# Windowed attention of a hybrid encoder layer: the heads as one stream over the tiles, and a bias table written with 16 rows a head in place of 128

## The chip, the cores and the metric

The kernel runs on one core of one Trainium2 chip. The metric is the time of one execution on the device in microseconds (us), from the first to the last instruction of the core and the little that lies around them. Most executions of one kernel agree within 0.3%. The engines are named as in the profile: PE is TensorE (matmuls and transposes; PEld its weight loads), DVE is VectorE, ACT is ScalarE, POOL is GpSimd, SP is SyncE, which here issues nearly all transfers (SPq is its queue). All five run their own instruction list in order and wait for each other on semaphores.

## The reference, cut to what matters

The layer has an attention part and a recurrent part (RG-LRU) that share one input projection, then an output projection and a mixture of experts. Sequence 2048, width 1024, 8 query heads of 64 in 2 key groups, window 128.

```python
q = rmsnorm(q, q_gain) * (HEAD_DIM ** -0.5)
k = rmsnorm(k, k_gain)
# per block of 128 queries: 3 neighbouring blocks of 128 keys
s = einsum('bnqkgd,bnskd->bnkgqs', qb, kw)
bias = rel_bias[t5_bucket(rel)]                 # rel = key - query, one row of values per head
s = where(valid, s + bias, NEG_INF)             # |rel| <= 128, inside the sequence
m = maximum(max(s, -1), sink)
p = exp(s - m)
denom = sum(p, -1) + exp(sink - m)
o = einsum('bnkgqs,bnskd->bnqkgd', p / denom, vw)
h_f = associative_scan(a[0], u[0]);  h_b = associative_scan(a[1], u[1], reverse=True)
lru = (h_f + h_b) * gelu(gr)
mixed = concatenate([rmsnorm(attn, g_attn), rmsnorm(lru, g_lru)], -1)
x = x + mixed @ w_out
# then rmsnorm, routing to 2 of 32 experts, SwiGLU experts, sum into x
```

## The kernel before

The kernel has four stages. The first (about 0 to 380 us) normalises x, transposes it tile by tile (16 tiles of 128 rows), and runs the recurrent branch's projections, convolution, gates and forward scan in 8 groups of 256 rows. The second (about 380 to 850 us) is the one whose code the change touches most: attention and the backward scan. Then comes the output projection and the routing, and from about 870 us on everything up to the experts' end. All matmuls of the projections are made of three, from a high and a low part of each operand.

**Start of stage one.** SP issues the loads and stores in one list. Behind the weights stand: the write of `scr["bias"]` (L407), which copies the table's 8 rows of 512 values (`bias_row`, on 8 partitions) 128 times each into a scratch tensor in HBM; the broadcasts of the attention gain and the sink; `store_h(0)`, `store_h(1)`; then, in the first step, `store_h(2)` and `load_x(4)`. ACT squares each x tile when it lands (`square_x`, L566) and goes on in order. Much later (L449) one transfer reads the scratch tensor with a row pitch of 511, so that each of the 128 partitions sees the row shifted by one; that is the bias of all heads, `bias`, 128 x 8 x 384.

**Attention.** `attention_schedule` (L340) calls each engine's `tile_step` for t = 0 to 17. In step t the engines project tile t (q and k/v), and attend with the queries of tile b = t - 2 (`edge` is b where the step is written out at the ends, and None in the hardware loop, which holds two steps of the pattern, odd and even). Per head i: PE makes the scores (L1329) into one of two PSUM buffers `S_ps`; DVE adds the bias and takes the minimum with the negated sink in one instruction (L1108, with the row's extreme into `neg_max`); ACT takes the exponential (L784) from `s_buf` into `p_buf`, two buffers each; PE transposes the probabilities (`probs_T`, L1245) into the single buffer `PT_ps`; DVE (even heads, L1055) or ACT (odd heads, L741) copies them to `pT_buf`; PE multiplies by the values (`probs_v`, L1255) into `O_ps`. In PE's list the transposes of head i - 1 and the products of head i - 2 stand behind the scores of head i, with two chunks of the q projection or four of the k/v projection between. At a tile's end the lists are run dry: q and k are normalised and transposed (`transpose_qk`, L1295 and L1296), copied (`copy_qT` L1018, `copy_kT` L707), the last heads finished, and then denominators, division, norm of the output row (L1141 to L1154) follow on DVE, ACT and POOL before the next tile's first reduction on DVE.

**The backward recurrence** is spread over the same steps: ACT's decays, tanh and square in odd steps, and a square root with two table loads (`root`, L617) in head 1 of even steps; DVE's scan in even steps; the low and high parts of the result in odd steps.

## Time and profile before

| | |
|---|---|
| three runs | 2039.99, 2041.21, 2044.94 us, median 2041.21 |
| profiled execution | 2042.21 us, its span 2040.6 us |
| PE busy | 1785.5 us, 87% |
| PE weight loads busy | 1550.1 us, 76% |
| DVE busy | 1122.6 us, 55% |
| ACT busy | 1075.4 us, 53% |
| POOL busy | 333.0 us, 16% |
| TensorE clock granted, mean | 0.939 |

The share of busy time is an average over four stages with different limits. Further down, the strip of 40 slices (51 us each) shows where PE is not busy, and its clock row says how much of full speed the chip granted: 9 is full, 5 is half. A row of the timeline gives start, length, engine, line, operation, tiles and count; in brackets stands how long the engine had sat idle and who released it.

### The profile page before, as it was taken

How to read it: one execution, taken by the hardware profiler on the slowest of the kernel's cores; microseconds unless marked ns; L12 is line 12 of the kernel's file. 1: busy time of each engine (PE TensorE's matmuls, PEld its weight loads, DVE VectorE, ACT ScalarE, POOL GpSimd, SP SyncE). 2: the span in 40 equal slices, each digit the busy share in tenths (PEclk: the TensorE clock that was granted, in tenths of full speed). 3: DMA queues.
4: the chain of work that ended last, by engine and by line, in shares of the span. 5: the costliest groups of instructions: out<-in, count | busy, mean ns of one | idle time of the engine just before them, and what ended most of it. 6: DMA issues, size and time to landing. Idle time of an engine off the chain costs nothing. (4 is left out here: it accounts for less than half of the span.)

```text
span 2040.6 us, 32518 instructions
## 1 busy us (share of the span) xinstructions
PE 1785.5 (87%) x10567; PEld 1550.1 (76%) x10568; DVE 1122.6 (55%) x1816; ACT 1075.4 (53%) x1704; POOL 333.0 (16%) x432
## 2 busy tenths in 40 slices
PE   6298998779888888689994499999999999999997
PEld 5288897567777776578883388888888888888886
DVE  3153555565666565433345276688875848556452
ACT  3155766654545455311111286688865858556462
POOL 1000000101110110200005322222222222222221
PEclk9598998899989998799996699999999999999999
DMA  7443343442323221365554588799996969757651
GB/s 219 129 145 131 128 162 138 169 151 93 123 103 103 96 102 59 121 212 191 185 195 128 189 297 282 263 360 368 365 344 213 348 216 323 262 177 258 210 171 35
DMA packets 173363, 396.26 MB, mean 194 GB/s; under 512 B 17848, under 2 KB 43920, under 8 KB 173296
## 3 DMA queue, kind: packets, MB, share of 16 engines
q1 hardware_dynamic: 156232, 352.64, 49.1%
q0 software_dynamic: 16960, 42.92, 8.5%
q8 instruction: 31, 0.51, 0.1%
q14 instruction: 20, 0.16, 0.0%
q10 hardware_dynamic: 120, 0.03, 0.0%
HBM read 309.49 MB, written 95.73 MB: 199 GB/s over the span
## 5 line engine op out<-in xcount | busy, mean ns | idle before, releaser
L2154 DVE TENSOR_TENSOR ring_w_lo<-ring_raw,ring_w_hi 128x1024 fp32r<-128x1024 f32 x380 | 444.7, 1219 | 120.8 <-ACT ring_w_hi L2104 120.8
L2104 ACT CAST ring_w_hi<-ring_raw 128x1024 fp32r<-128x1024 f32 x372 | 370.9, 1048 | 0.0
L2222 PE MATMUL moe_U_ps<-ring_w_hi,moe_x_hi 128*128 128x256 f32 x752 | 215.0, 286 | 0.0
L2226 PE MATMUL moe_U_ps<-ring_w_hi,moe_x_lo 128*128 128x256 f32 x752 | 211.6, 281 | 0.0
L2225 PE MATMUL moe_U_ps<-ring_w_lo,moe_x_hi 128*128 128x256 f32 x752 | 211.1, 281 | 0.0
L1209 PE MATMUL J_ps<-h_area,w_hi 128*128 128x256 f32 x512 | 155.3, 303 | 47.6 <-DVE h_area L819 40.1
L2222 PE MATMUL moe_G_ps<-ring_w_hi,moe_x_hi 128*128 128x512 f32 x376 | 149.7, 398 | 2.5 <-DVE moe_x_lo L2159 2.5
L2222 PE MATMUL moe_Y_ps<-ring_w_hi,moe_h_hi 128*128 128x512 f32 x376 | 151.7, 404 | 0.0
L2225 PE MATMUL moe_G_ps<-ring_w_lo,moe_x_hi 128*128 128x512 f32 x376 | 149.5, 397 | 0.0
L2226 PE MATMUL moe_G_ps<-ring_w_hi,moe_x_lo 128*128 128x512 f32 x376 | 149.5, 397 | 0.0
L2226 PE MATMUL moe_Y_ps<-ring_w_hi,moe_h_lo 128*128 128x512 f32 x376 | 149.4, 397 | 0.0
L2225 PE MATMUL moe_Y_ps<-ring_w_lo,moe_h_hi 128*128 128x512 f32 x376 | 148.7, 395 | 0.0
L784 ACT ACTIVATE att_buf<-att_buf,neg_max 128x384 f32<-128x384 f32 (+1 forms) x128 | 76.8, 600 | 135.4 <-DVE neg_max L1108 134.6
L1210 PE MATMUL J_ps<-h_area,w_hi 128*128 128x256 f32 x512 | 147.3, 288 | 0.0
L2225 PEld LDWEIGHTS moe_U_ps<-ring_w_lo,moe_x_hi 128*128 128x128 f32 x752 | 141.6, 188 | 2.3
L2222 PEld LDWEIGHTS moe_U_ps<-ring_w_hi,moe_x_hi 128*128 128x128 f32 x752 | 141.6, 188 | 2.0
L2226 PEld LDWEIGHTS moe_U_ps<-ring_w_hi,moe_x_lo 128*128 128x128 f32 x752 | 141.5, 188 | 0.0
L1209 PEld LDWEIGHTS J_ps<-h_area,w_hi 128*128 128x128 f32 x512 | 100.2, 196 | 53.7 <-DVE h_area L819 42.0
L2113 ACT CAST moe_h_hi<-moe_H_ps 128x256 fp32r<-128x256 f32 x94 | 35.1, 374 | 182.5 <-PE moe_H_ps L2244 182.5
L1108 DVE CUSTOM_DVE_ANT_0 att_buf<-S_ps,bias,neg_sink 128x384 f32<-128x384 f32 (+1 forms) x128 | 76.1, 597 | 92.2 <-PE S_ps L1329 90.4
L1329 PE MATMUL S_ps<-kT,qT 128*128 (+2 forms) x256 | 116.2, 540 | 2.6 <-DVE qT L1018 2.5
L2044 POOL DMA_INDIRECT out<-moe_y_row,moe_add_row x49 | 80.3, 1638 | 218.9 <-ACT moe_y_row L2137 213.7
(311 smaller groups left out, 4105.9 us busy)
## 6 DMA issues: line engine op xcount, KB each, us to landing
ring_raw<-in_w_gate SPq DMA_DIRECT2D x64, 1024.0 KB, 7.9
ring_raw<-in_w_up SPq DMA_DIRECT2D x64, 1024.0 KB, 7.8
ring_raw<-in_w_down SPq DMA_DIRECT2D x64, 1024.0 KB, 10.1
x_in<-in_x SPq DMA_DIRECT2D x16, 512.0 KB, 5.4
s_h_hi<-h_area SPq DMA_DIRECT2D x16, 512.0 KB, 2.7
s_h_lo<-h_area SPq DMA_DIRECT2D x16, 512.0 KB, 4.0
h_area<-s_h_hi SPq DMA_DIRECT2D x16, 512.0 KB, 4.5
h_area<-s_h_lo SPq DMA_DIRECT2D x16, 512.0 KB, 5.7
```

What stands on the lines that cost most here:

```text
L784: nc.scalar.activation(p_buf[i % 2][:, c0:c1], s_buf[i % 2][:, c0:c1], ACT.Exp, bias=neg_max[:, i:i + 1], scale=-1.0, accum_out=exp_sum[:, ...
L1108: nc.vector.tensor_tensor_reduce(out=s_buf[i % 2][:, c0:c1], in0=S_ps[i % 2][:, c0:c1], in1=bias[:, i, c0:c1], scale=1.0, scalar=neg_sink[ ...
L1209: nc.tensor.matmul(branch_ps[jj], w_hi[:, c, cols], hi, start=c == 0, stop=False)
L1210: nc.tensor.matmul(branch_ps[jj], w_hi[:, c, cols], lo, start=False, stop=False)
L1329: nc.tensor.matmul(S_ps[i % 2][:, c0:c1], qT[par][:, i, :], kT[:, bass.ds(k0 + c0, c1 - c0)], start=True, stop=True).then_inc(scores_done, 1)
L2044: nc.gpsimd.indirect_dma_start(out=out, out_offset=bass.IndirectOffsetOnAxis(ap=add_row[1][:, 2:3], axis=0), in_=y_row[:, :], in_offset=No ...
L2104: nc.scalar.copy(w_hi[:, n, :], raw[:, n, :]).then_inc(w_hi_ready, 1)
L2113: nc.scalar.copy(h_hi[:, 2 * half:2 * half + 2, :], H_ps[half]).then_inc(h_hi_ready, 1)
L2154: nc.vector.tensor_tensor(w_lo[:, n, :], raw[:, n, :], w_hi[:, n, :], ALU.subtract).then_inc(w_ready, 1)
L2222: leading = nc.tensor.matmul(out, hi, w_hi[:, slot, cols], start=first, stop=False)
L2225: nc.tensor.matmul(out, hi, w_lo[:, slot, cols], start=False, stop=False)
L2226: return nc.tensor.matmul(out, lo, w_hi[:, slot, cols], start=False, stop=last)
```

## The change

Four things are changed.

1. The bias table is written 16 times a head instead of 128 (a scratch tensor of 8 x 16 x 512 values), and read back in 8 transfers of 16 partitions.
2. PE's list of a head now holds the transposes of head i - 2 and the products of head i - 3, and at a tile's border these are the last heads of the tile before: the lists are no longer run dry (`lagged`). `neg_max` and `exp_sum` are doubled.
3. The exponential is taken in place; there are four buffers instead of two and two, and DVE's reduction waits for the transposes of head i - 4.
4. Within a step the k/v projection comes first (chunks at heads 0 to 2, `KV_AT`), the q projection after it (heads 2 to 6, `Q_AT`); the scaling and transposing of q is done in the step after; denominators, division and norm of a tile are done in heads 1 to 6 of the next; the parts of the backward recurrence move to other heads. Three steps more are written out ahead of the loop, which goes round five times instead of six.

```diff
+SPREAD = 16
-        neg_max = sb("neg_max", [P, HEADS])
-        exp_sum = sb("exp_sum", [P, HEADS])
+        neg_max = [sb(f"neg_max{i}", [P, HEADS]) for i in range(2)]
+        exp_sum = [sb(f"exp_sum{i}", [P, HEADS]) for i in range(2)]
-        s_buf = [att_buf[:, i, :] for i in range(2)]
-        p_buf = [att_buf[:, 2 + i, :] for i in range(2)]
+        p_buf = [att_buf[:, i, :] for i in range(4)]
...
-            for t in range(3):
+            for t in range(5):
...
+        def lagged(b, i, n, edge):
+
+            if i >= n:
+                return b, i - n, edge
+            return b - 1, i - n + HEADS, edge if edge is None else edge - 1
...
-            sp.dma_start(scr["bias"], bias_row[:, None, :].to_broadcast([HEADS, P, RELS])).then_inc(bias_spread, 16)
+            sp.dma_start(scr["bias"], bias_row[:, None, :].to_broadcast([HEADS, SPREAD, RELS])).then_inc(bias_spread, 16)
...
-            shifted = bass.AP(scr["bias"].tensor, P - 1, [[RELS - 1, P], [P * RELS, HEADS], [1, KEYS]])
-            sp.dma_start(bias[:, :, :], shifted).then_inc(bias_loaded, 16)
+            for p in range(0, P, SPREAD):
+                shifted = bass.AP(scr["bias"].tensor, P - 1 - p, [[RELS - 1, SPREAD], [SPREAD * RELS, HEADS], [1, KEYS]])
+                sp.dma_start(bias[p:p + SPREAD, :, :], shifted).then_inc(bias_loaded, 16)
...
 # ACT, each step
+                for i in range(HEADS):
+                    if i == 4 and earlier(edge, 1):
+                        square_o(b - 1)
+                    if i == 7 and proj:
+                        square_q(t)
+                        copy_kT(t)
+                    wait(act, neg_ready, 8 * b + i + 1)
+                    nc.scalar.activation(p_buf[i % 4][:, c0:c1], p_buf[i % 4][:, c0:c1], ACT.Exp,
+                                         bias=neg_max[par][:, i:i + 1], scale=-1.0,
+                                         accum_out=exp_sum[par][:, i:i + 1]).then_inc(probs_ready, 1)
+                    if i % 2 == 1 and (i > 1 or earlier(edge, 1)):
+                        pT_copy(*lagged(b, i, 2, edge))
+                    if i == 3 and proj:
+                        square_k(t)
+                    if i == 7 and earlier(edge, 1):
+                        high_a(b - 1)
...
+                    elif i == 1 and second:
+                        root(NGRP + s.half - 1)
...
+                    if third and i == 6:
+                        wait(act, sq_mm, s.half)
+                        nc.scalar.activation(sq, h_b[:, :, :], ACT.Square).then_inc(squared, 1)
+                    if first and i == 6:
                         square_a()
...
 # DVE, each step
                 for i in range(HEADS):
+                    if i == 3 and prev:
+                        divide_o(b - 1)
                     wait(dve, scores_done, 8 * b + i + 1)
-                    wait_apart(dve, probs_ready, 8 * b + i - 1, scores_passed)
+                    wait_apart(dve, pT_done, 8 * b + i - 3, scores_passed)
...
+                    if i % 2 == 0 and (i > 0 or prev):
+                        pT_copy(*lagged(b, i, 2, edge))
+                    if i == 0 and prev2:
+                        low_a(b - 2)
+                    if i == 1 and prev:
+                        denominators(b - 1, 1 - par)
+                    if i == 1 and prev_q:
+                        scale_q(t - 1)
+                    if i == 3 and prev_q:
+                        copy_qT(t - 1, 1 - par)
+                    if i == 4 and prev:
+                        mean_o(b - 1)
                     if i == 4 and proj:
+                        sum_k(t)
+                    if i == 5 and proj:
+                        scale_k(t)
+                    if i == 5 and prev:
+                        norm_o(b - 1)
+                    if i == 7 and proj:
                         sum_q(t)
...
 # PE, each step
+            KV_AT = (0, 3, 6, 8, 8, 8, 8, 8, 8)
+            Q_AT = (0, 0, 0, 1, 3, 5, 7, 8, 8)
...
+                    if i >= 2 or prev:
+                        probs_T(*lagged(b, i, 2, edge))
+                    if proj and KV_AT[i + 1] > KV_AT[i]:
+                        project_kv(KV_AT[i], KV_AT[i + 1])
+                    if i == 2 and prev_q:
+                        transpose_q(t - 1, b)
+                    if proj and Q_AT[i + 1] > Q_AT[i]:
+                        project_q(Q_AT[i], Q_AT[i + 1])
+                    if i == 1 and fourth:
+                        wait(pe, kT_ready, t if edge != NT - 2 else NT)
+                        sum_squares(s.half - 2)
+                    if i == 6 and prev:
+                        transpose_a(b - 1)
+                    if i == 6 and proj:
+                        transpose_k(t, s.half)
+                    if i >= 3 or prev:
+                        probs_v(*lagged(b, i, 3, edge))
```

PE's list before, at the end of a tile in the hardware loop: the last head's scores, the products of heads 5 to 7, and the transposes of q and k between them.

```order
L1329 MATMUL S_ps<-kT,qT 128x384
L81 REGISTER_ALU
L1245 MATMUL J_ps<-ident,att_buf 128x128 x3
L1255 MATMUL J_ps<-x_in,att_buf 128x64 x3
L81 REGISTER_ALU
L1295 MATMUL T_ps<-ident,q_row 128x128 x4
L1296 MATMUL T_ps<-ident,k_row 128x128
L81 REGISTER_ALU
L1245 MATMUL J_ps<-ident,att_buf 128x128 x3
L1255 MATMUL J_ps<-x_in,att_buf 128x64 x6
```

The same place after, from the transposes of the output row and of k in head 6 to the first scores of the next tile (L1428 are the scores, L1340 the transposes of probabilities, L1351 the products with the values).

```order
L1333 MATMUL T_ps<-ident,k_row 128x128
L1351 MATMUL J_ps<-x_in,att_buf 128x64 x3
L82 REGISTER_ALU
L1428 MATMUL S_ps<-kT,qT 128x384
L1340 MATMUL J_ps<-ident,att_buf 128x128 x3
L1351 MATMUL J_ps<-x_in,att_buf 128x64 x2
L1351 ISA
L1351 MATMUL J_ps<-x_in,att_buf 128x64
L82 ISA x2
L1428 ISA
L1428 MATMUL S_ps<-kT,qT 128x384
```

Head 7 is now three short pieces without a projection, and the next tile's scores follow it directly.

DVE's list before, at the end of a tile: the copies of q, then denominators, division and norm, one behind the other.

```order
L1018 TENSOR_SCALAR qT<-T_ps,q_scale 64x512 x2
L1141 TENSOR_TENSOR sink_dif<-sink,neg_max 128x8
L1143 TENSOR_TENSOR denom<-exp_sum,sink_exp 128x8
L1145 RECIPROCAL rdenom<-denom 128x8
L1149 TENSOR_TENSOR o_row<-J_ps,rdenom 128x512
L94 TENSOR_SCALAR o_scale<-o_sum 128x1
L1154 SCALAR_TENSOR_TENSOR o_row<-o_row,o_scale,attn_gain 128x512
```

DVE's list after, at the same place: the sum for q and the sink's difference, then the reduction of the next tile's head 0 (L1181), a copy of transposed probabilities (L1106) and the low part of an output two tiles back (L1099).

```order
L1033 TENSOR_REDUCE q_sum<-q_sq 128x8
L1036 TENSOR_SCALAR q_rstd<-q_sum 128x8
L1111 TENSOR_TENSOR sink_dif<-sink,neg_max 128x8
L82 ISA
L82 REGISTER_ALU
L1181 ISA att_buf,neg_max<-S_ps,bias,neg_sink 128x384
L1181 ISA neg_max 128x1
L82 ISA
L82 REGISTER_ALU
L1106 COPY att_buf<-J_ps 128x384
L1099 TENSOR_TENSOR a_lo<-T_ps,a_hi 128x512
```

The five small steps of the output row have gone from this place into heads 1 to 5 of the next tile.

## Rows read from the trace of the kernel before

**Rows 1.** The page's strip of 40 slices, 51 us each: PE busy and its clock.
```profile
PE   6298998779888888689994499999999999999997
PEclk9598998899989998799996699999999999999999
```
**Rows 2.** Stages: window, length, busy PE, PEld, DVE, ACT, POOL, clock, DMA share, GB/s.
```profile
394.00:849.00 455.00, 393.02 (x2278) 322.55 (x2278) 270.42 (x657) 234.75 (x576) 49.04 (x44) 0.91 0.31 106
870.00:2041.00 1171.00, 1083.82 (x6211) 941.99 (x6209) 668.25 (x811) 624.87 (x766) 252.55 (x339) 0.96 0.73 243
```
**Rows 3.** Timeline of SP's queue, 31 to 77 us (start, length of the issue).
```profile
31.82 0.86 SPq L407 DMA_DIRECT2D s_bias<-u_t  x1
32.73 14.62 SPq L408 DMA_DIRECT2D attn_gain<-in_out_norm_attn  x1
...
76.29 1.03 SPq L372 DMA_DIRECT2D x_in<-in_x  x1
```
**Rows 4.** Transfers from 30 to 100 us in 40 slices of 1.75 us.
```profile
GB/s 358 402 323 100 50 49 50 50 50 49 126 50 58 52 50 164 85 51 200 49 106 144 50 185 66 145 344 365 293 213 190 68 0 0 0 0 131 396 283 94
```
**Rows 5.** Timeline, 37 to 94 us: DVE, ACT and PE around the long wait.
```profile
37.14 1.22 DVE L819 TENSOR_TENSOR h_area<-T_ps,h_area 128x1024 fp32r<-128x1024 f32 x1 [5.33 <-ACT h_area L575]
85.90 1.06 ACT L566 ACTIVATE junk<-x_in 128x1024 bf16<-128x1024 f32 x1 [43.54 <-DMA x_in<-in_x]
93.44 0.58 PE L1209 MATMUL J_ps<-h_area,w_hi 128*128 128x256 f32 x1 [39.49 <-DVE h_area L819]
```
**Rows 6.** The load of the bias: issue (L449) and its time to landing.
```profile
L449 SPq DMA_DIRECT2D bias<-s_bias x1: 389/389/389, 342.1 to 342.1; - x1
DMA to landing us min/median/max: 8.5/8.5/8.5
```
**Rows 7.** Whom PE waited for in the attention stage: total, times, longest.
```profile
PE J_ps L1245 <- ACT att_buf L784: 32.4, 20, 8.0
PE J_ps L1245 <- ACT att_buf L741: 16.0, 15, 2.1
```
**Rows 8.** PE's timeline in two steps of the loop, 570 to 612 us.
```profile
573.84 0.87 PE L1245 MATMUL J_ps<-ident,att_buf 128*128 128x128 f32 x3 [2.36 <-ACT att_buf L784]
575.68 1.59 PE L1329 MATMUL S_ps<-kT,qT 128*128 x2
...
582.60 0.86 PE L1329 MATMUL S_ps<-kT,qT 128*128 x2
...
585.66 0.86 PE L1329 MATMUL S_ps<-kT,qT 128*128 x2
586.36 0.49 PE L1245 MATMUL J_ps<-ident,att_buf 128*128 128x128 f32 x3
586.69 0.78 PE L1255 MATMUL J_ps<-x_in,att_buf 128*128 x6
587.30 0.86 PE L1329 MATMUL S_ps<-kT,qT 128*128 x2
...
601.66 0.81 PE L1329 MATMUL S_ps<-kT,qT 128*128 x2
...
604.65 0.86 PE L1329 MATMUL S_ps<-kT,qT 128*128 x2
...
609.79 1.90 PE L1304 MATMUL T_ps<-ones,x_pad 128*128 128x64 f32 x16
```
**Rows 9.** Groups by line, attention stage: ACT's exponential, DVE's reduction, ACT's copy.
```profile
L784 ACT ACTIVATE att_buf<-att_buf,neg_max 128x384 f32<-128x384 f32 (+1 forms) x128 | 76.8, 600 | 135.4 <-DVE neg_max L1108 134.6
L1108 DVE CUSTOM_DVE_ANT_0 att_buf<-S_ps,bias,neg_sink 128x384 f32<-128x384 f32 (+1 forms) x128 | 76.1, 597 | 92.2 <-PE S_ps L1329 90.4 <-issue 1.2
L741 ACT COPY att_buf<-J_ps 128x384 f32<-128x384 f32 (+1 forms) x64 | 29.3, 457 | 21.1 <-PE J_ps L1245 20.9
```
**Rows 10.** PE's scores: first of step 3, first of step 16, last of step 17.
```profile
414.68 0.91 PE L1329 MATMUL S_ps<-kT,qT 128*128 x2
...
795.57 1.51 PE L1329 MATMUL S_ps<-kT,qT 128*128 128x384 f32 x4
...
840.06 0.71 PE L1329 MATMUL S_ps<-kT,qT 128*128 128x256 f32 x2
```

523 lines of the change are left out of this document (272 added, 251 removed).

## The prediction, made before the changed kernel was run

> **What bounds the kernel now.** I read the page's strip of slices first. PE is the engine to keep busy: 9 tenths from slice 21 on, but 2 tenths in the second slice (51 to 102 us) and 7 to 8 in slices 8 to 16, where attention runs; the clock row is at 5 or 8 to 9 there [rows 1]. The stages say the same: attention lasts 455 us with PE busy 393.0, DVE 270.4, ACT 234.8 and a clock of 0.91, while the stage from 870 us on has PE busy 1083.8 of 1171 [rows 2]. The change doesn't touch that last stage, so 1171 us stand. Two things are open: the hole at 54 to 93 us and the attention stage.
>
> **The hole.** The timeline shows PE idle for 39.49 us up to 93.44, released by DVE, and ahead of it ACT idle for 43.54 us up to 85.90, released by a load of x [rows 5]. That load was issued at 76.29, behind the write of the bias table (31.82) and a broadcast whose issue alone took 14.62 us [rows 3]: SP could not issue because its queue was full. The reader should see in the transfer row that from the fourth slice on (35 us) the rate falls to 50 GB/s, and comes back to 344 in the 27th (75.5 us) [rows 4]. The write is 8 x 128 x 2 KB = 2.1 MB; at 50 GB/s it takes 42 us, and that is how long the low rate lasts.
>
> **Attention.** PE's waits in this stage are nearly all at the transposes of probabilities: 32.4 us for ACT's exponential, 16.0 us for ACT's copy [rows 7]; and after a wait of 2.36 us its next scores take 1.59 us instead of 0.86, the lower of the two clock levels (1.2 against 2.4 GHz) [rows 8]. So this stage is a chain of PE, DVE, ACT and PE, with PE's own work close under it. From the first scores of step 3 to the first of step 16 the trace has 795.57 - 414.68 = 380.9 us for 13 steps, 29.3 each [rows 10].
>
> **The change part by part.**
>
> *The table's write.* 128 packets instead of 1024, 0.26 MB: at the same 50 GB/s 5 us instead of 42. What then holds the load of x? The SP list has `store_h(2)` ahead of it, which waits for DVE's h at 37.14 + 1.22 = 38.4 [rows 5]; its two issues and the load's follow by 40. In the queue there stand ahead: the table until about 41, six stores of 512 KB, and the load itself, 3.7 MB; at 344 to 365 GB/s [rows 4] that is 10 to 11 us, so the load lands at about 52 and ACT goes on 34 us earlier than at 85.90. From there to PE's restart everything is as now (93.44 - 85.90 = 7.5 us): PE restarts at 59.5. It has work until 93.44 - 39.49 = 53.95, so a hole of 5.5 us stays, and the gain is 34. Bounds: 39.5 if the load lands so early that PE never waits; 27 if the stores ahead move at the 200 GB/s that rows 4 show while they mix (3.7 MB in 18.5 us). I take 34, nearest to the dense row.
>
> *The bias load* becomes eight issues at 0.39 us [rows 6], 2.7 us more on SP at 342 us, behind which stand stores and `load_h(2)`. It landed after 8.5 us; eight pieces of 16 partitions could be slower, at worst the 50 GB/s above, 31 us for 1.6 MB, ending at 376. DVE wants it at 394: nothing, either way.
>
> *The heads' order.* I price a step by what PE must do at full clock. A head without projection is 587.30 - 585.66 = 1.64 us (0.70 scores, 0.33 transposes, 0.61 products); with two chunks of q it is 604.65 - 601.66 = 2.99, so 1.35 more; with four chunks of k/v 585.66 - 582.60 = 3.06, so 1.42 more [rows 8]. A step: 8 x 1.64 + 4 x 1.35 + 2 x 1.42 = 21.4; nine transposes of q, k and output at 0.33 / 3 = 1.0; the sums of squares, 1.90 every second step, 0.95 less its overlap: together 23.3. DVE needs 270.4 / 16 = 16.9 a step and ACT 14.7 [rows 2], both under it, unless their lists make PE wait. From the start of a head's scores to the end of its exponential there are 0.86 + 0.60 + 0.08 + 0.60 + 0.19 [rows 8, 9] and handoffs, some 2.5 us. PE wanted the result one head later, and now wants it two heads later, 5.4 to 6.7 us behind the scores where projections stand between. So the wait for the exponential goes, also the one behind the square root with its two table loads in even steps, which costs ACT about 3.7 us.
>
> What is late next is the tile's border, where head 7 has no projection. PE's transposes for head 6 stand 1.64 + 0.65 us behind the scores of head 7, but need ACT's copy for head 5 (one buffer), and ACT has in its head 7 the square of q, the copy of kT, the exponential and then that copy (0.46 [rows 9]). The exponential can't end before 2.5 us, the copy not before 2.95: PE waits 0.7. In odd steps two squares of 1.05 us stand ahead of this on ACT and the wait is 1.4, partly for kT at the next tile's first scores. Mean 1.05. That gives 24.3 a step; for handoffs that I can't see I add 0.7: **25.0**. Over 13 steps 325, 56 less than 380.9. Bounds: 23.3 (78 less), and 27 (30 less), halfway to the present pace.
>
> *Waits added.* DVE's reduction of head i now waits for transposes of head i - 4, two heads old on PE: nothing. The division in head 3 stands ahead of that head's reduction and waits for the last products of the tile before, made on PE in head 2: 0.7 us later reduction, with 2 us to spare. On SP the load of the next h stands behind a store that waits for DVE's head 6 of odd steps; it is needed a whole step later.
>
> *The ends.* In step 2 both wait for DVE's forward scan until 394 and then run a little faster: 2 us (bounds 0 and 4). Steps 16 and 17 have no projection; now 840.06 - 795.57 = 44.5 us [rows 10]. They are bound by DVE's 17.8 and 14.4 us of work, by copies on alternate engines, and the low clock: I take 19.5 and 15, 10 less (bounds 4 and 14). The drain behind the last scores gets a sum of squares and more small steps: 1.5 us more.
>
> *Sum* against the profiled execution, 2042.2 us (span 2040.6 and 1.6 around it; 1.0 over the median of the three runs): 34 + 56 + 2 + 10 - 1.5 = 100.5 less, **1941.7**; as a median **1941**.
>
> **Rivals.**
>
> *A. The attention stage stays a chain.* Brief waits recur in each head, the clock falls once a tile as now, and a step takes 28 us: 13 x 1.3 = 17, ends 5. With 34 that gives 1985. For it: three engines in order, with little slack at the border, and one buffer `PT_ps`. Against: rows 7 name mainly the wait that gets a head more. Chance 0.17.
>
> *B. The load of x stays late.* Another thing fills the queue (the broadcast, whose issue of 14.62 us [rows 3] I put down to the table; the six stores), ACT restarts at about 70 and the gain is 16. Then 1959. Against: the low rate begins and ends with the table's volume. Chance 0.13.
>
> *C. The table's write isn't what is slow:* it costs the same whatever its rows, and only attention gains: 1975. The rate at exactly 2.1 MB speaks against it. Chance 0.04.
>
> *D. Slower: the clock.* PE's list is now broken every head into pieces that wait on fresh semaphores, three of them behind each other without projection at the border. If the clock stays at its lower level for a share s of the step's work, a step costs 25 + 23.3 s. Now it is 0.91 on average in this stage [rows 2]. The other gains are 34 + 10, so the kernel gets slower from (380.9 + 44) / 13 = 32.7 us a step, s = 0.33; at s = 0.4, 34.3 a step, 2062. Against: from 582.60 to 587.30 PE goes through groups of all three kinds with no wait and at full clock [rows 8], and the change makes such stretches longer. Chance 0.03.
>
> The Trainium skill has a rule that speaks for D ("TensorE: Matmul & The Clock Gate", A second HAM failure mode: psum-queue depth-cycling): a PE that idles very briefly between groups of matmuls often enough falls back to the low clock again and again, though no single gap is long. By the rule the waits of 0.7 to 1.4 us at each border would do it. The trace shows the lower level behind the wait of 2.36 us and the full one where there is none [rows 8], and nothing between; so I hold it possible, not likely.
>
> **How the numbers follow.** Forecast 0.63, with its own range from 1920 (39.5 + 66 + 14 + 2) to 1968 (31 + 39 + 4); A 0.17, B 0.13, C 0.04, D 0.03. The range that should hold 8 in 10 takes in B and most between it and A: 1922 to 1980. A measurement of this kernel can tell 0.3% (6 us) from no change. All but D lie more than 50 us below the present time: faster 0.96, same 0.01, slower 0.03.
>
> **What would show it.** ACT's wait for x of 43.54 us should be about 10, and PE's hole about 5 instead of 39; the low transfer rate should last some 5 us. The waits for the exponential in attention should fall from 32.4 to under 8, and the distance of the first scores of steps 3 and 16 from 381 to 325. The clock of the stage should rise from 0.91 to 0.97 or more. I am wrong if PE's waits go over to the copies (a step of 28), if ACT restarts after 60 us, or if the clock in attention falls.

## The result, and the profile after

The changed kernel takes 1918.2 us (median of four runs, 1917.4 to 1920.8) against 2040.6 us before (2035.7 to 2044.9): the ratio is 0.9403, 95% interval 0.9379 to 0.9426. The forecast was 1941 with a range of 1922 to 1980: the sign and the two places of the gain were right, the size was 22 us short, and the time lies outside the range. The profiled execution took 1920.8 us, span 1919.2.

Where the gain comes in, as places that both traces have, with the forecast of the prediction's sum at the same place:

| place on PE | before | after | gained | forecast |
|---|---|---|---|---|
| resumes after the hole [rows 5] | 93.44 | 56.36 | 37.1 | 34 |
| first scores of step 2 | 381.81 | 347.32 | 34.5 | 34 |
| first scores of step 3 [rows 10] | 414.68 | 375.88 | 38.8 | 36 |
| first scores of step 16 [rows 10] | 795.57 | 689.98 | 105.6 | 92 |
| last scores [rows 10] | 840.06 | 722.55 | 117.5 | 102 |
| first product of the output projection | 857.74 | 742.62 | 115.1 | 100.5 |
| first transposes of the experts | 1147.58 | 1027.11 | 120.5 | 100.5 |
| end of the span | 2040.6 | 1919.2 | 121.4 | 100.5 |

The strip of the page after, to be held against [rows 1]:

```profile
PE   6988997799999986999935999999999999999997
PEclk9999998899999998999967999999999999999998
```

The second slice is full. Of the dip over slices 8 to 17 there are left slices 7 and 8 (the wait of step 2) and 15 and 16 (the drain and PE's wait of 9.52 us for the first operand of the output projection). SP's queue after, from the table's write to the load of x (start, length of the issue), is the counterpart of [rows 3]:

```profile
31.87 0.86 SPq L419 DMA_DIRECT2D s_bias<-u_t  x1
32.78 0.41 SPq L420 DMA_DIRECT2D attn_gain<-in_out_norm_attn  x1
...
33.77 3.92 SPq L389 DMA_DIRECT2D s_h_hi<-h_area  x1
...
42.81 1.20 SPq L384 DMA_DIRECT2D x_in<-in_x  x1
```

The broadcast that took 14.62 us to issue takes 0.41. The transfer rate from 30 to 100 us in 40 slices of 1.75 us, against [rows 4], and ACT and PE at the hole, against [rows 5]:

```profile
GB/s 369 399 371 136 170 409 407 412 391 321 94 9 0 0 0 206 372 314 12 5 0 0 147 377 229 384 70 0 0 0 0 103 398 314 94 110 337 152 0 0
```

```profile
48.82 1.06 ACT L592 ACTIVATE junk<-x_in 128x1024 bf16<-128x1024 f32 x1 [7.62 <-DMA x_in<-in_x]
56.36 0.58 PE L1299 MATMUL J_ps<-h_area,w_hi 128*128 128x256 f32 x1 [3.52 <-DVE h_area L868]
```

The low rate lasts two slices, 3.5 us (136 and 170 GB/s), and the stores behind it run at 391 to 412 GB/s. ACT's wait for x fell from 43.54 to 7.62 us and PE's hole from 39.49 to 3.52.

The loop of the attention stage is taken here from the first scores of step 3 to the first of step 16. (The changed kernel writes out steps 3 and 4, two steps more than the kernel before and not three.) In the windows view (busy time and count of PE, PEld, DVE, ACT, POOL, then clock, DMA share, GB/s), first of the kernel before, then of the kernel after:

```profile
414.70:795.50 380.80, 338.34 (x1997) 278.63 (x1997) 229.61 (x550) 196.11 (x480) 43.20 (x39) 0.93 0.31 106
```

```profile
375.90:690.00 314.10, 307.71 (x1974) 256.96 (x1974) 223.81 (x550) 189.94 (x480) 42.75 (x39) 0.99 0.38 127
```

PE was idle for 380.8 - 338.3 = 42.5 us and is now for 6.4; and nearly the same instructions keep it busy for 307.7 instead of 338.3 us. So of 66.7 us, 36.1 are waits and 30.6 are busy time. Most of the busy time is the clock, but not all of it. The clock's records in these traces have 51.2 us at the lower level before and 3.4 us after, and time at half the clock is half lost: an estimate of 25.6 us against 1.7, so some 24 of the 30.6. The other 7 us of busy time no run here explains. PE's waits in these windows, before and after (total, times, longest):

```profile
PE J_ps L1245 <- ACT att_buf L784: 19.1, 14, 2.4
PE J_ps L1245 <- ACT att_buf L741: 14.3, 13, 2.1
PE T_ps L1295 <- issue: 4.7, 13, 0.5
```

```profile
PE S_ps L1428 <- issue: 5.8, 8, 1.6
PE J_ps L1340 <- ACT att_buf L760: 2.1, 6, 0.5
```

The wait for the exponential is gone, and the one for the copy nearly. The row "issue" is new: PE stands for up to 1.6 us ahead of scores.

### The profile page after: what moved, and what is told of

It reads as the page before. It is cut to its first block and busy times, and to the rows that moved or that the text cites. A ratio compares the mean times of both kernels' runs of the same rounds, so it can differ in the third digit from the quotient of the medians.

```text
span 1919.2 us, 32338 instructions
## 1 busy us (share of the span) xinstructions
PE 1745.1 (91%) x10567; PEld 1522.3 (79%) x10568; DVE 1115.9 (58%) x1816; ACT 1068.2 (56%) x1704; POOL 334.1 (17%) x432
## 5 line engine op out<-in xcount | busy, mean ns | idle before, releaser
L1181 DVE CUSTOM_DVE_ANT_0 att_buf<-S_ps,bias,neg_sink 128x384 f32<-128x384 f32 (+1 forms) x128 | 76.7, 600 | 84.4 <-PE S_ps L1428 81.3
L1428 PE MATMUL S_ps<-kT,qT 128*128 (+2 forms) x256 | 108.2, 504 | 18.4 <-DVE neg_max L1181 9.6
```

The costliest lines, as they stand in the source:

```text
L1181: nc.vector.tensor_tensor_reduce(out=p_buf[i % 4][:, c0:c1], in0=S_ps[i % 2][:, c0:c1], in1=bias[:, i, c0:c1], scale=1.0, scalar=neg_sink[ ...
L1428: nc.tensor.matmul(S_ps[i % 2][:, c0:c1], qT[par][:, i, :], kT[:, bass.ds(k0 + c0, c1 - c0)], start=True, stop=True).then_inc(scores_done, 1)
```

## The experiments

All kernels of a group ran on one chip together with runs of the kernel before (medians of 2041 to 2048 us by chip), so ratios to it are compared. Where a few us count, the traces are compared by the places of the table above: the 13 steps of the loop repeat within 0.1 us from trace to trace of the same attention code.

### Each part alone

*Table alone*: the kernel before with

```diff
-to_broadcast([HEADS, P, RELS])
+to_broadcast([HEADS, SPREAD, RELS])     # SPREAD = 16, eight loads
```

> The kernel before with the bias table of 16 rows and its eight loads alone; the attention is that of before. Theory (the two parts add): TensorE restarts at about 56.4 us as in the changed kernel instead of 93.44, first scores of step 3 come at about 378 to 380 us instead of 414.7, and from there on everything runs as before, so the time is 2041 - 35 = 2006 us (range 2002 to 2009). Rival 1 (the 121 us are not a sum: the early restart is given back by the chain of the attention, or at its first wait): the lead is 37 us at the restart and under 25 us at the end, 2016 us or more. Rival 2 (the table part is what carries the 6 us that the output projection and the stage after it lost without being touched): the lead is 35 us at the first scores and 41 us at the end, 2000 us.

Ratio 0.9789 (0.9759 to 0.9820). PE resumes at 57.57 us, first scores at 348.61 (33.2 us earlier), and the loop takes 380.9 us with clock 0.93, as before. The lead is kept, and the 13 steps are those of before to 0.1 us; so rival 1's chain doesn't give it back. The end of this trace is only 29.3 us earlier, for a reason that comes below (its wait for the experts' rows is 40.3 us against 36.1). It is the slowest of the four runs, though, and the ratio is 43 us (37 to 49) of 2041, more than the trace's 33: by the time alone rival 2 can't be told from the theory.

*Stream alone*: the changed kernel with

```diff
-SPREAD = 16
+SPREAD = 128
```

> The changed kernel with the table written 128 times, so the attention stream alone. Theory: TensorE restarts at about 93.4 us, the 13 middle steps are 24.2 us each as in the changed kernel, and the time is 1918 + 35 = 1953 us (range 1950 to 1957). The step length does not depend on the table. Rival 1 (part of the step's 24.2 us came from the state in which the earlier restart left the clock or the stores): a step takes over 24.6 us and the time is 1960 us or more. Rival 2 (the 6 us lost after the attention belong to the stream, by the stores and the order in which they leave): the distance from the first mix product to the end is 1178 to 1180 us as in the changed kernel (1176.6) and not 1183 as before; Rival 3 (they belong to the table's earlier start): that distance is 1183 us.

Ratio 0.9591 (0.9564 to 0.9618). PE resumes at 95.22, the loop takes 314.1 us, 24.16 a step, as in the changed kernel. The loop doesn't depend on the table, and within the intervals the parts add: 2.1% and 4.1% alone, 6.0% together. On this chip the median is 1964.7 us, above the theory's range, because the kernel before is slower there as well; by the ratio it is 1958, at the end of that range. The distance from the first mix product to the end is 1185.3 us, longer than before (1182.8), and 1186.5 with the early table alone. So neither part shortened it in its own trace, as rivals 2 and 3 would have it; each is one trace of a stage that scatters by more than the 6 us in question, as will be seen.

### Why a step fell from 29.3 to 24.2 us

The prediction said: because PE wants the exponential two heads behind the scores instead of one. The variant takes that back, with the copies and the division of a tile moved one head along with it:

```diff
-                        probs_T(*lagged(b, i, 2, edge))
+                        probs_T(*lagged(b, i, 1, edge))
-                        probs_v(*lagged(b, i, 3, edge))
+                        probs_v(*lagged(b, i, 2, edge))
```

> The changed kernel with the turn of the probabilities one head behind the scores instead of two, and the product with v two behind instead of three; the stream still runs over the borders of the tiles and the buffers stay four. Theory A (the distance is what removed the waits: the largest, maximum to exp to turn, takes longer than one head's products of about 2.3 us): TensorE waits for the exp at each of 8 heads again; before, that wait was 2.36 us at a head that had the same distance, less what of it was the drain at a border; a step is 24.2 + 8 x 0.3 to 8 x 0.6 = 26.6 to 29 us, and the time is 1918 + 14 x 2.4 to 14 x 4.8 = 1952 to 1985 us. Theory B (that the stream isn't run dry at a tile's border is what counts): a step stays within 0.5 us of 24.2 and the time is under 1926 us.

Ratio 0.9404 (0.9378 to 0.9430), loop 316.2 us, 24.32 a step. Theory A, the prediction's own reason, falls: the second head of distance is worth 2.1 us over 13 steps. Theory B's number holds (24.32 us a step, 1925.5 us); whether its reason is the whole one is asked further down. The next three ran together with the changed kernel again.

> The changed kernel again, unaltered, so that the variants stand beside it on one chip and in one set of rounds. Landmarks expected as in its first trace: first scores of step 3 at 375.9 us, of step 16 at 690.0, pair of steps 48.4, ratio to the kernel before 0.940. What is open: of the 6.3 us that came after the attention, in a stage that the change doesn't touch, which wait repeats. In the first trace the waits there were 36.1 to 34.7 (rows of x for the experts), 11.9 to 10.9 (late_both), 11.6 to 10.5 (mix_alo) and 4.9 to 2.8 (mix_w_lo); in the four variants since, the first was 36.4 to 40.3. Theory: they vary by run, and this run puts the distance from the first mix product to the first expert transposes anywhere in 284 to 294. Rival: it is 284.5 again, a property of the change.

Ratio 0.9414 (0.9400 to 0.9428), loop 314.1 us. From first mix product to first expert transposes 284.1 us, near the 284.5 of its first trace and as this run's rival had it; but the other traces show below that it is no property of the change.

*The root ahead of the exponential*, with one head of distance and with two:

```diff
-                    elif i == 1 and second:
+                    elif i == 0 and second:
                         root(NGRP + s.half - 1)
```

> The kernel with the distance of one head (turn one behind, products two behind), and with ScalarE's square root of the decays (two table loads, about 3.7 us) ahead of the exponential of head 1 in even steps, as the kernel before had it, instead of behind it. Theory A (with one head of distance the wait hung on where ScalarE's other work stood, and the changed kernel moved it behind): the wait of 2.4 us comes back once in a pair of steps, with the lower clock behind it; a pair takes 48.6 + 2.4 + 1 = 52 us and the time is 1925 + 6.5 x 3.4 = 1947 us. Theory B (the place of that work is of no account, the waits came from the drain at the border): a pair stays at 48.6 within 0.5 and the time at 1925 within 3.

> The changed kernel (distance of two heads) with the same move of the square root ahead of the exponential of head 1. Theory A' (this is what the second head of distance is for: it covers 3.7 us of ScalarE's work): no wait for an exponential, a pair within 0.5 us of 48.4, the time within 3 us of the changed kernel. Rival (the root is longer than what two heads give, since the exponential before it, its copy and the root are one after the other): PE waits 1 us or more once a pair, 49.5 to 50 us, and 7 to 10 us more in all.

Ratios 0.9415 (0.9400 to 0.9429) and 0.9404 (0.9386 to 0.9422), loops 316.3 and 314.1 us: nothing, either way. Theory A of the first falls, and the rival of the second. The trace of the first shows what stands beside the root on ACT (first fence) while PE works (second):

```profile
546.41 1.28 ACT L643 ACT_TABLE_LOAD   x1
547.71 1.15 ACT L643 ACTIVATE u_t<-u_t,tiny 128x1024 f32<-128x1024 f32 x1
548.88 1.28 ACT L809 ACT_TABLE_LOAD   x1
550.17 0.62 ACT L809 ACTIVATE att_buf<-att_buf,neg_max 128x384 f32<-128x384 f32 x1
```

```profile
548.32 1.89 PE L1361 MATMUL T_ps<-ones,x_pad 128*128 128x64 f32 x16
550.05 0.83 PE L1350 MATMUL J_ps<-x_in,att_buf 128*128 x6
...
551.42 0.49 PE L1339 MATMUL J_ps<-ident,att_buf 128*128 128x128 f32 x3
```

The exponential ends at 550.8 and PE wants it at 551.42: in that head PE has the sums of squares, which the change moved there from head 4, and products with the values and of k/v. In the kernel before PE waited 2.36 us for the same root [rows 8].

*Every tile run dry at its end*, with one head of distance:

```diff
+                probs_T(b, 7, edge)      # at the end of the tile's own step
+                probs_v(b, 6, edge)
+                probs_v(b, 7, edge)
```

> The kernel with the distance of one head, and with every tile run dry at its end: the turn of head 7 and the products of heads 6 and 7 stand at the end of the tile's own step, and ScalarE's copy for head 7 there too, ahead of the exponential of the sinks. Everything else, four buffers and the places of ScalarE's and VectorE's other work, as in the changed kernel. Theory (the border is a term of its own): behind the scores of head 7 PE waits for reduction and exponential, 2.0 to 2.5 us less 0.6 of products, and for the copy, 0.5 us, in every step; 2 to 2.4 us a step and the lower clock behind it, 0.5 to 1: a pair takes 48.6 + 5 to 7 = 53.5 to 55.5 us and the time is 1925 + 14 x 2.5 to 14 x 3.5 = 1960 to 1974 us. Rival (the kernel before waited 1.85 and 0.46 us there, so the border is worth 2.3 us a pair and no more, since projections cover the rest): 51 us a pair, 1942.

Ratio 0.9550 (0.9535 to 0.9564), loop 335.3 us: 19.1 us more than with one head of distance alone, 51.6 a pair, between theory (53.5 to 55.5) and rival (51) and nearer the rival. Only a third of it is waiting. The windows view of the loop of this kernel, and two stretches of it:

```profile
380.30:715.60 335.30, 321.37 (x1984) 265.63 (x1983) 220.09 (x548) 192.34 (x481) 42.92 (x40) 0.97 0.35 118
```

```profile
500.00:507.00 7.00, 5.58 (x41) 4.64 (x40) 4.71 (x13) 5.47 (x12) 0.31 (x1) 1.00 0.44 149
507.00:514.00 7.00, 7.00 (x29) 5.68 (x28) 2.36 (x4) 1.31 (x5) 1.33 (x1) 0.53 0.56 197
```

PE's idle time rose from 7.8 to 13.9 us, its busy time from 308.4 to 321.4. In the first stretch PE waits once, 1.42 us up to 506.59, for the exponential; in the next it is busy throughout, at a clock of 0.53 instead of 1.00. The clock's records have 21.2 us of this loop at the lower level, against 3.4 with one head of distance alone: by estimate 9 of the 13 us of busy time. There are five waits of 1.42 us in this loop, and the lower level came soon after three of them.

*Projections in fewer heads*, in the changed kernel and in the drained one:

```diff
-            KV_AT = (0, 3, 6, 8, 8, 8, 8, 8, 8)
-            Q_AT = (0, 0, 0, 1, 3, 5, 7, 8, 8)
+            KV_AT = (0, 4, 8, 8, 8, 8, 8, 8, 8)
+            Q_AT = (0, 0, 0, 2, 4, 6, 8, 8, 8)
```

> The changed kernel (distance of two heads, stream over the border) with TensorE's projections put into fewer heads: k/v in heads 0 and 1 (4 chunks each) and q in heads 2 to 5 (2 each), none in heads 6 and 7, as many empty heads as in the kernel before; in the changed kernel they stand in heads 0 to 6. Theory P (what makes the waits go is mostly that TensorE has projections to do in nearly each head, which cover maximum and exponential): heads 6, 7 and the next head 0 run at the pace of the chain; with a distance of two heads PE waits 0.5 to 1 us more at the border, a pair takes 49.5 to 51 us against 48.4, and the time is 1921 + 7 to 17 = 1928 to 1938 us. Theory L (with two heads of distance the place of the projections is free): a pair within 0.4 us of 48.4, the time within 3 us of 1921.

Ratio 0.9444 (0.9420 to 0.9468), loop 321.3 us, 49.4 a pair: theory P, at its low end, 7.2 us for the loop.

```profile
375.10:696.40 321.30, 306.28 (x1974) 255.97 (x1974) 224.29 (x550) 190.06 (x480) 42.77 (x39) 1.00 0.37 124
```

The clock stays at 1.00 in it, with five waits of 1.41 or 1.42 us and shorter ones of 0.9 between.

> The drained kernel (distance of one head, every tile run dry at its end, a step 25.79 us) with the projections in heads 0 to 5 only, as above. Two things are then undone at once. Theory P: heads 6 and 7 and the drain have nothing beside them; 1.85 us of wait at head 7's or 6's turn come back and the lower clock behind them: a pair goes from 51.6 to 54 to 56 us, the time to 1949 + 6.5 x 2.5 to 4.5 = 1965 to 1978 us. Rival: the drain had cost all there is to lose at that place, and the pair stays within 1 us of 51.6, the time under 1956.

Ratio 0.9584 (0.9556 to 0.9611), loop 342.4 us, 52.7 a pair: 7.1 us more than drained alone; less than the theory's 54 to 56 and at the edge of what the rival allowed (52.6).

*Root and sums of squares in their old places too*:

```diff
-                    if i == 1 and fourth:
+                    if i == 4 and fourth:
                         ...
                         sum_squares(s.half - 2)
```

> The same with ScalarE's square root ahead of head 1's exponential and TensorE's sums of squares in head 4 of even steps instead of head 1, as the kernel before had both. What is left of the changed kernel's attention are the four buffers with the exponential in place, and smaller orders. The root alone moved had cost nothing (a pair 48.64 against 48.66), and its trace shows why: the exponential of head 1 ended 0.7 us before TensorE wanted it, and in that head stand 1.9 us of sums of squares and 1.1 of products. Theory: with both away PE waits 2 to 2.5 us there, and the pair comes within 1 us of the kernel before (57.4): 3 us more than with projections bunched and tiles drained, the time 1985 to 2000 us. Rival (buffers are a part of their own): it stays under 55.5 us a pair.

Ratio 0.9639 (0.9596 to 0.9682), loop 348.4 us. The two places together cost 6.0 us here, where the root alone had cost nothing; which of the two it is was not split. The rival holds (53.6 a pair; the kernel before takes 58.6, and not 57.4 as these expectations have it), and 32.5 us of the 66.8 are still not undone.

*The buffers*, once in the changed kernel and once as one part alone in the kernel before:

```diff
-p_buf[i % 4]
+p_buf[i % 2]
```

> The changed kernel with two buffers for a head's scores and probabilities instead of four; VectorE's reduction of head i then waits for the turn of head i - 2, which with a distance of two heads stands right behind the scores of head i. Theory: the reduction starts 0.3 to 0.5 us later in each head, which TensorE feels only where a head has no projection or VectorE is late at a border: a step 24.2 to 25 us, 1921 + 0 to 10. Rival (the reduction is now tied to the turn, which waits for the exponential of two heads ago and so for ScalarE's root of 3.7 us): each wait for ScalarE goes on to the next maximum, 25 to 27 us a step, 1931 to 1960.

Ratio 0.9465 (0.9439 to 0.9492), loop 318.3 us (+4.2), 24.5 a step, and steps 16 and 17 another 4.9 us. The step is the theory's; the time is at or beyond the end of its range (1935 us, or 1932 by the ratio, against at most 1931), since the last two steps cost as much as the loop.

> The kernel before with four buffers, exponential in place, and nothing else: the exponential no longer waits for a turn, the reduction waits for the turn of four heads ago. Theory (buffers are no part of their own while each tile runs dry): a pair of steps stays within 1 us of 57.4 and the time within 6 us of the kernel before. Rival (they are the open 33 us): 52.5 us a pair, 33 us less, ratio 0.984.

Ratio 0.9995 (0.9984 to 1.0006), loop 381.2 us: nothing. In these two kernels four buffers are worth something to the stream and nothing to the tiles run dry.

*The tile's epilogue in one go*, on top of all that was undone:

```diff
                 sink_part(b, par)
+                denominators(b, par)
+                divide_o(b)
+                mean_o(b)
+                norm_o(b)
```

(and ScalarE's square, GpSimd's root between them)

> The last of the undone series (distance one, drained, projections in heads 0 to 5, root and sums of squares as before: 26.8 us a step, 348.4 over 13) with the tile's epilogue in one go at its end as well: VectorE's denominators, division, mean and norm, ScalarE's square of the output and GpSimd's root between them, instead of in heads 1 to 5 of the next tile. VectorE then stands at the border until ScalarE and GpSimd have answered, and the first reduction of the next tile waits for it. Theory: 2 to 3 us a step more, 29 to 29.8 us, that is the kernel before (29.3), and a time of 1971 + 14 x 2.2 to 14 x 3 = 2002 to 2013 us. Rival (projections of heads 0 and 1 cover it): under 1 us a step, under 1985 us.

Ratio 0.9761 (0.9738 to 0.9784), loop 375.7 us, 28.9 a step: 27.3 us more, the largest piece, 2.1 us a step and so the theory's low end (the time, 1998 us, is 4 under its range); the rival falls. DVE's timeline at a border of this kernel, with its waits:

```profile
525.62 0.17 DVE L1112 TENSOR_TENSOR denom<-exp_sum,sink_exp 128x8 f32<-128x8 f32 x1 [1.47 <-ACT sink_exp L844]
...
527.51 0.69 DVE L1120 TENSOR_TENSOR o_row<-J_ps,rdenom 128x512 f32<-128x512 f32 x1 [1.49 <-PE J_ps L1339]
528.99 0.15 DVE L1126 TENSOR_SCALAR o_scale<-o_sum 128x1 f32<-128x1 f32 x1 [0.79 <-ACT junk L764]
529.82 0.75 DVE L1130 SCALAR_TENSOR_TENSOR o_row<-o_row,o_scale,attn_gain 128x512 f32<-128x512 f32 x1 [0.67 <-POOL o_scale L102]
530.49 0.61 DVE L1176 CUSTOM_DVE_ANT_0 att_buf<-S_ps,bias,neg_sink 128x384 f32<-128x384 f32 x1
```

DVE asks ACT, PE, ACT and POOL one after the other, 4.4 us of waiting in 6.4 us, and only then comes the first maximum of the next tile (530.49, waiting for nothing: its scores had been there). PE feels it as a wait for the exponential, 23.2 us in the loop without this edit and 42.8 with it:

```profile
PE J_ps L1339 <- ACT att_buf L809: 23.2, 17, 2.0
```

```profile
PE J_ps L1328 <- ACT att_buf L806: 42.8, 29, 2.0
```

The kernel before has the same order at its border, but shorter waits in it, 1.7 us with the one of 0.27 ahead of the denominators:

```profile
565.90 0.15 DVE L94 TENSOR_SCALAR o_scale<-o_sum 128x1 f32<-128x1 f32 x1 [0.79 <-ACT junk L796]
566.73 0.75 DVE L1154 SCALAR_TENSOR_TENSOR o_row<-o_row,o_scale,attn_gain 128x512 f32<-128x512 f32 x1 [0.67 <-POOL o_scale L101]
567.40 0.61 DVE L1108 CUSTOM_DVE_ANT_0 att_buf<-S_ps,bias,neg_sink 128x384 f32<-128x384 f32 x1
```

So the 27.3 us are what the epilogue costs in this kernel; what it cost in the kernel before, beside the other parts, was not measured by itself.

The series in one table (loop of 13 steps):

| undone, one on top of the other | loop us | added | PE idle | clock |
|---|---|---|---|---|
| nothing (changed kernel) | 314.1 | | 6.4 | 0.99 |
| second head of distance | 316.2 | 2.1 | 7.8 | 0.99 |
| stream over the border | 335.3 | 19.1 | 13.9 | 0.97 |
| projections in heads 0 to 6 | 342.4 | 7.1 | 18.4 | 0.96 |
| places of root and sums | 348.4 | 6.0 | 24.2 | 0.96 |
| epilogue within the next tile | 375.7 | 27.3 | 43.1 | 0.95 |
| kernel before | 380.9 | 5.2 | 42.5 | 0.93 |

Each number holds for this order of undoing, and the parts need not be independent. The last 5.2 us (buffers and small orders together) were not split.

### The table's write

> The changed kernel with 64 rows of the table (two loads of it instead of eight). Theory (the write costs its bytes at 50 GB/s, and all behind it in the queue waits): 1.05 MB take 21 us, until about 53; the load of x lands at about 62 and PE restarts at about 70 us against 56.4 with 16 rows and 93.4 with 128; the time is 1921 + 13 = 1934 us. Rival (a full queue is what costs, that is the 14.6 us in which SP could not issue, and not the bytes): with 512 packets instead of 1024 the issue of the next transfer is short, PE restarts before 60 us, and the time is within 3 us of the changed kernel.

Ratio 0.9477 (0.9459 to 0.9494); PE resumes at 73.21, near the theory's 70. With 16, 64 and 128 rows the changed kernel's attention has PE resume at 56.36, 73.21 and 95.22 (93.44 in the kernel before): 0.35 and 0.34 us a row (0.32), and a row is 8 x 2 KB, so 47 to 52 GB/s. Cost goes by the rows written; whether by their bytes or by the number of 2 KB packets these runs can't tell, as both change together. The rival falls, also by the issues: in this kernel the broadcast's issue took 0.47 us, and the wait moved to the stores behind it (4.3 to 5.0 us each for the first four).

*128 rows, but from ACT's queue*:

```diff
-            sp.dma_start(scr["bias"], ...)
+                    act.dma_start(scr["bias"], ...)     # ahead of copy_xr(0, 0)
```

> The changed kernel with 128 rows of the table, written from ScalarE's queue instead of SP's (issued ahead of its first copy of the products, a little later than now). Rival 1 (order in SP's queue is what costs: the load of x stands behind the write): SP issues freely, x lands at about 50 us, PE restarts before 62 us, and the time is 1921 + 0 to 6. Theory (the write holds the transfer engines or the port of eight partitions, whichever queue issued it; packets of other queues take turns with it): the stores and the load of x move at the mixed rate of 100 to 200 GB/s, 3.7 MB in 18 to 37 us, PE restarts at 65 to 85 us, and the time is 1930 to 1950 us.

Ratio 0.9578 (0.9555 to 0.9602), beyond the theory's slow end: 1961 us, or 1955 by the ratio, against 1950, and PE resumes at 87.72 against 85. Rival 1 falls. The transfers from 30 to 100 us (busy share of the 16 engines in tenths, and the rate):

```profile
DMA  9996999957854544444444444432320005980000
GB/s 360 381 393 236 408 329 337 303 125 129 229 94 98 118 112 105 87 57 50 50 51 53 48 51 50 51 43 46 53 47 26 14 5 229 360 300 9 0 5 0
```

```profile
41.72 4.02 SPq L384 DMA_DIRECT2D x_in<-in_x  x1
80.16 1.06 ACT L590 ACTIVATE junk<-x_in 128x1024 bf16<-128x1024 f32 x1 [38.95 <-DMA x_in<-in_x]
```

SP issued the load of x at 41.72 us, 34.6 us earlier than before, and ACT still got it only at 80.16. So moving the write to another queue gives PE's restart 5.7 to 7.5 us (87.72 against 93.44 and 95.22), and writing 16 rows gives it 37 to 39. From about 60 us on, with the load of x still under way, the rate is 50 GB/s and the engines' share is at 4 tenths. That the write holds the load up within the transfer engines fits this, but is not shown by itself. The Trainium skill has both rules ("DMA: Bandwidth & Descriptors", Issuing engines are not separate DMA queues, and Rules for kernel authors): transfers of all issuing engines run on the same 16 transfer engines and take turns there, and a transfer whose outermost dimension is smaller than 16 is confined to at most so many of them. The write's outermost dimension is 8 heads, which would be half of the 16; the share of 4 tenths agrees. Whether a write with another outermost dimension would be fast was not tried.

### A better version?

*ScalarE's square of the output after head 5* instead of 6 (one number).

> The changed kernel with ScalarE's square of the attention's output rows done after head 5 instead of head 6 of the odd steps. In the changed kernel TensorE waits 0.71 us at the first scores of the even step that follows, once in a pair of steps (48.4 us), and 0.37 us for the buffer of an exp. Theory (ScalarE is late at the border by the work between its exps of heads 6 and 7): the 0.71 us go, 6 or 7 times, and the time is 4 us less, 1914 (0.998). Rival 1 (the wait moves to head 5 and is as long): 1918, no change within 1 us. Rival 2 (the square in front of head 6's exp collides with that head's copy): 2 to 5 us more.

Ratio 0.9407 (0.9385 to 0.9429). The 0.71 us at the border are gone from the trace, 0.37 us remain, now in each step, and the loop takes 311.6 instead of 314.1 us (as in the next two kernels). These 2.5 us, less than the theory's 4, can't be seen in the time.

Two more with it: 8 rows in the table; and 16 rows with the write behind the first later load of x.

> The changed kernel with 8 rows of the table (16 loads) and ScalarE's square of the attention's rows after head 5. Theory (0.32 us a row, as 128, 64 and 16 rows gave): the load of x lands 2.5 us earlier and PE's hole falls from 3.5 to 4.3 us to 1 to 2; the square gives 0.17 us a step, 2.2 us, seen before in the trace but not in the time. Together 4 to 5 us, 1917 us, ratio to the kernel before 0.939 against 0.9403 and 0.9414. Rival (the stores and the load set the landing): hole as before, 1919 to 1922.

> The changed kernel with the table's write (16 rows) and the two broadcasts issued behind the first later load of x instead of ahead of the stores, and the square after head 5. Transfers stand still from about 50 to 57 us there, so its 5 us fall into a pause. Theory: the load of x is issued at 39 to 40 us instead of 42.8 and lands at 45 to 46; no hole of PE at 54; the first scores come 3 to 4 us earlier and the time is 1916 us, ratio 0.9385. Rival (the write delays the next transfers instead, or the hole was covered by later waits): first scores within 1 us of 346.6, 1919 to 1922.

With 8 rows PE's hole is 1.15 us and it resumes at 54.84: so the theory is right on the hole, and the rival, which kept it, is not. In this trace the last scores come 8.6 us earlier than in the changed kernel. Yet the ratio is 0.9424 (0.9408 to 0.9439), no gain: the trace loses its lead behind the attention, and why is open. With the write behind the load the hole is gone, ACT gets x at 46.56, and the ratio is 0.9376 (0.9356 to 0.9397). That is clear of the 8 rows on the same chip and of the changed kernel's second measurement (0.9414), but overlaps with its first (0.9403). It is the lowest ratio measured, by 5 to 8 us, of which the trace shows 4 to 5 at the last scores: 2.5 in the loop and the rest ahead of it. That rest is within scatter, as the first scores of step 2 come anywhere from 341.0 to 349.3 us in the traces with 16 rows.

The larger scatter has a place behind the attention. From the first mix product to the first expert transposes, with the same code throughout, the 20 traces give 283.3 to 295.4 us, and from there to the end 891.8 to 893.2. Part of it may go with the chip: the four traces of one chip give 283.3 to 285.3, the two of another 290.5 and 295.4. The shortest trace and the longest in the one wait that differs most, for the rows of x that are gathered (of the kernel with the root ahead, then of the one with 8 rows):

```profile
PE moe_X_ps L2315 <- DMA moe_x_rows<-s_h,moe_listed: 34.7, 1, 34.7
```

```profile
PE moe_X_ps L2318 <- DMA moe_x_rows<-s_h,moe_listed: 42.9, 1, 42.9
```

## Why the prediction was right and wrong, step by step

**The bounds.** Right: a hole made by a late load, and a stage of waits with PE's work close under it. But the strip was misread: PE is not at 9 tenths from slice 21 on, slices 22 and 23 are at 4 [rows 1]. There lies the wait for the gathered rows, and the scatter.

**The table, 34 us.** Right in mechanism as far as tested: 50 GB/s, the size of the write and not the queue that issues it; ACT restarted at 48.8 (forecast 52) because the stores ran at some 400 GB/s, above the 344 to 365 that I took, and PE's hole was 3.5 us (5.5). The gain of 37.1 us at the restart is 34.5 at the first scores. Most of what this trace lost lies in one stretch of the same program part, where the kernel before ran at full clock and this one didn't, so that PE got through 22 instructions and not 33: first 360 to 370 us of the kernel before, then 323 to 333 of the one after.

```profile
360.00:370.00 10.00, 6.92 (x33) 5.27 (x32) 6.94 (x12) 5.41 (x11) 2.05 (x1) 1.00 0.43 156
```

```profile
323.00:333.00 10.00, 7.07 (x22) 5.49 (x21) 6.89 (x12) 5.49 (x11) 2.05 (x1) 0.66 0.44 154
```

The second trace of the changed kernel restarts 35.4 us earlier than the kernel before and has its first scores 35.2 earlier, so the loss is no fixed price of the change; 34 was met by both.

**The bias load and the added waits, nothing.** Right: no wait of PE names either.

**The middle steps, 25.0 us: the step that failed.** Its parts "24.3" and "for handoffs that I can't see I add 0.7" give 25.0; measured 24.16. The 0.7 had no row behind it, and times 13, with the 0.14 below 24.3, it is 10.9 of the 20.9 us by which the sum missed. That 24.3 lies so near is luck in part: the border was taken as 1.05 us a step and is 0.71 + 0.37 in two steps, and PE's own work was taken as 23.3 and is 307.7 / 13 = 23.7, so two errors of some 0.5 went against each other.

**"PE wanted the result one head later, and now wants it two heads later. So the wait for the exponential goes."** The wait went, the reason was wrong: one head does it as well, within 2.1 us of 66.7. By the series of variants, in its order, what counts is that PE has other work when ACT or DVE is late (the next tile's scores at the border, 19.1 us; projections over seven heads, 7.1; root and sums of squares, 6.0), and most of all that DVE no longer stands through the epilogue (27.3). I had read [rows 7] by the name of the wait, ACT's exponential, and not asked what the exponential waited for.

**Step 2 and the ends.** Step 2 gave 4.3 (forecast 2), steps 16 and 17 11.9 (10), the drain cost 2.4 (1.5): sizes, small.

**"1171 us stand."** From the first mix product to the end it was 6.3 us less, the second largest part of the miss. The stage repeats in the changed kernel (1176.6 and 1176.8 us from its first product to the end) but is 1185.3 in the stream alone and 1187.6 with 8 rows, so no effect of the change can be told here from scatter between traces. A range must hold it, and mine left no room for it below.

**The rivals.** A (28 us a step) fell. B fell by ACT's restart at 48.8 us, with 0.41 us for the broadcast's issue, and C by PE's at 56.36. D fell: the stage's clock rose to 0.99. The Trainium skill's rule on it ("TensorE: Matmul & The Clock Gate", A second HAM failure mode: psum-queue depth-cycling) isn't borne out by waits as short as these: 0.71 us once a pair, and even 1.42 us in the kernel with bunched projections, left the loop at 0.99 to 1.00. In the drained kernel three of five waits of as much were followed by the lower level. So the length of one wait does not decide it here, and what does stays open.

**The range.** 1922 lay 19 us under the forecast. The forecast's own range (1920 to 1968) came nearer, but not there, and it doesn't follow from the bounds set before it. They were 39.5, 78, 4 and 14 at the fast end and 27, 30, 0 and 4 at the slow one, less 1.5: 134 and 59.5 us, 1908 to 1983, which holds the result. The range took 66 for 78 and 31 and 39 for 27 and 30 without a reason, and the middle steps gave 66.7.

## What to carry to other kernels

Price a step by the bound engine's own work at full clock and add only for waits that a row shows. Where waits go, the lower clock can go too: here some 24 us, by estimate, on top of 36.1 us of waits. A wait's name tells who was last, not who was late: follow it one engine further, and look for an engine that asks several others in turn at a border (here worth 27 of 67 us, with the other parts undone). The write of long rows from 8 partitions ran at its own low rate, 50 GB/s, and what was issued behind it paid for it, from the same queue and from another. And the bounds of a sum's terms, added up, should be the range, unless a reason is given.

## What I had not expected of the hardware

- The lower clock costs two thirds as much as the waits ahead of it: in the loop the time at the lower level went from 51.2 us to 3.4, by estimate 24 us of PE's 30.6 us less busy time, beside 36.1 us less idle time; in the drained kernel 6.1 us more of idle time came with 13 us more of busy time, 9 of it by the clock.
- Waits of one length, 1.42 us, were followed by the lower level in three cases of five in one kernel, and in none of five in another.
- The write at 50 GB/s held up transfers of another queue as well: a load issued at 41.72 us arrived at 80.16.
- The stores and the load behind them ran at 391 to 412 GB/s once the write was out of their way.
- An untouched stage of 290 us varied by 12 us between traces, with one gather wait between 34.3 and 42.9 us.
